# Input projection: affine and norm steps moved later, sums of weights formed in every token group

### What does this kernel compute?

```python
z = (h @ w_in + b_in).astype(F32)                     # (2112, 1024) @ (1024, 4120)
mq, mk, mv, mo, mi, mf, gqkv, gg, gb, ga, hq, hf, hi, hg = split_cols(z)
conv = jax.nn.silu(sum(cw[j] * xc[:, j:j + L] for j in range(CONV_W)))   # gqkv with its history
gq = l2norm(heads(gq, G_HEADS)) * HEAD_DIM ** -0.5    # a * rsqrt(sum(a * a) + eps), per head
gk = l2norm(heads(gk, G_HEADS))
jax.nn.sigmoid(mo); jax.nn.silu(gg); jax.nn.silu(hg)  # output gates
lf = jnp.logaddexp(jnp.log(lb), jnp.log1p(-lb) + jax.nn.log_sigmoid(hf))
kk = (1.0 - lb) * jax.nn.sigmoid(-hf)
```

### What was edited?

The sums are formed in each token group and are neither stored nor loaded. The affine steps go from steps 0 and 1 to steps 2 and 3 of the next unit, and what follows them moves too; the four head sums of a unit go from steps 4, 6, 1, 3 to 6, 1, 3, 5. The setup of constants goes from ahead of the first unit to its last step. GpSimd's stores are put in another order.

```diff
 # SyncE: loads; store_sums is gone
             def load_w(n, i):
-                if i not in steps(n) or (is_fresh(n) and i not in W_PARTS):
+                if i not in steps(n) or i not in W_PARTS:
                     return
                 sp.wait_ge(wlo_ready, count(n - 2, i))
-                if i:
-                    sp.wait_ge(s_out[u], s_stored(n - 2))
-                if i not in W_PARTS or (i == 3 and not is_fresh(n)):
-                    src = d["w_sums_in"][r, :, (WS3, WS1, WS2, WS4).index(W_OF[i])]
-                else:
+                sp.wait_ge(sums, 4 * full(n - 1))
...
 # TensorE
-                    if is_in(n - 2, 0, CHUNK_NORMED) and i in (4, 6):
-                        head_sums(n - 2, 0, i // 6)
-                    if is_in(n - 3, 0, CHUNK_NORMED) and i in (1, 3):
-                        head_sums(n - 3, 1, i // 3)
+                    if is_in(n - 2, 0, CHUNK_NORMED) and i == 6:
+                        head_sums(n - 2, 0, 0)
+                    if is_in(n - 3, 0, CHUNK_NORMED) and i in (1, 3, 5):
+                        head_sums(n - 3, *((0, 1), (1, 0), (1, 1))[i // 2])
 # ScalarE
             def after(m, i):
                 n = m - 1
-                if 0 <= n < UNITS and i < 2 and chunk_of(n, i) is not None:
-                    affine(n, i)
+                if i in (2, 3) and 0 <= n < UNITS and chunk_of(n, i - 2) is not None:
+                    affine(n, i - 2)
...
-                    if i in (2, 4):
-                        conv_square(n, i // 4)
-                    if i == 4:
-                        act.preload_act_table_set(LN_EXP)
-                    if i == 6:
-                        norm_log(n, 0, 0)
+                if is_in(n, 0, CHUNK_NORMED) and i in (4, 6):
+                    conv_square(n, i // 6)
                 n = m - 3
                 if is_in(n, 0, CHUNK_NORMED):
-                    if i in (0, 2, 4):
-                        norm_log(n, *((0, 1), (1, 0), (1, 1))[i // 2])
-                    if i in (3, 5):
-                        norm_root(n, i // 5)
+                    if i == 0:
+                        act.preload_act_table_set(LN_EXP)
+                    if i in (0, 2, 4, 6):
+                        norm_log(n, i // 4, i // 2 % 2)
+                    if i == 3:
+                        norm_root(n, 0)
+                if is_in(m - 4, 0, CHUNK_NORMED) and i == 0:
+                    norm_root(m - 4, 1)
 # VectorE
-                    if is_in(n, r, CHUNK_CONV) and i == (1, 3)[r]:
+                    if is_in(n, r, CHUNK_CONV) and i == (3, 5)[r]:
                         conv_taps(n, r)
...
-                    if i == 4 and n + 2 < UNITS and is_fresh(n + 2) and not is_single(n + 2):
+                    if i == 4 and n + 2 < UNITS and not is_single(n + 2):
                         sums_of(n + 2)
...
+                    if n == 0 and i == PRODUCTS - 1:
+                        dve.memset(share[:], 0.0).then_inc(cst, 1)
...
```

More of the change, by code:

```diff
@@ L433, in project_in @@
         ps = ctx.enter_context(nc.psum_tensor("pin_ps", [P, PRODUCTS + 1, 512], F32))
-        s_out = [S(f"s_out{u}") for u in range(2)]
         w_in = [[S(f"w_in{u}{i}") for i in range(PRODUCTS)] for u in range(2)]
@@ L449, in project_in @@
         rank = lambda n: n % IN_UNITS
-        is_fresh = lambda n: group(n) == 0
         opens_block = lambda n: rank(n) == 0
@@ L459, in project_in @@
         rows = lambda n, r: full(n) if r else n
-        fresh_before = lambda n: full(min(n, IN_UNITS))
         def count(n, i):
             return sum(len(steps(m)) for m in range(n)) + sum(1 for j in steps(n) if j <= i)
-        w_landed = lambda n, i: 16 * sum(1 for m in range(n % 2, n + 1, 2) if m >= 2 and i in steps(m) and (i in W_PARTS or not is_fresh(m)))
-        s_stored = lambda n: 32 * sum(1 for m in range(n % 2, n + 1, 2) if is_fresh(m) and not is_single(m))
+        w_landed = lambda n, i: 16 * sum(1 for m in range(n % 2, n + 1, 2) if m >= 2 and i in steps(m) and i in W_PARTS)
         cell = lambda a, i: a[:, i].rearrange("p (k c) -> p k c", k=KH)
@@ L517, in load_w @@
                 u, r = n % 2, rank(n)
-                if i not in steps(n) or (is_fresh(n) and i not in W_PARTS):
+                if i not in steps(n) or i not in W_PARTS:
                     return
                 sp.wait_ge(wlo_ready, count(n - 2, i))
-                if i:
-                    sp.wait_ge(s_out[u], s_stored(n - 2))
-                if i not in W_PARTS or (i == 3 and not is_fresh(n)):
-                    src = d["w_sums_in"][r, :, (WS3, WS1, WS2, WS4).index(W_OF[i])]
-                else:
-                    o, half = W_PARTS[i]
-                    src = d["w_in"][IN_PAIRS[r][o]].rearrange("p k c -> p (k c)")[:, half * CELL:(half + 1) * CELL]
-                sp.dma_start(wp[:, u, W_OF[i]], src).then_inc(w_in[u][i], 16)
[L530 to L534, removed]
+                sp.wait_ge(sums, 4 * full(n - 1))
+                o, half = W_PARTS[i]
+                src = d["w_in"][IN_PAIRS[r][o]].rearrange("p k c -> p (k c)")[:, half * CELL:(half + 1) * CELL]
+                sp.dma_start(wp[:, u, W_OF[i]], src).then_inc(w_in[u][i], 16)
             def load_x(b, j):
@@ L541, in _ @@
             for n in range(UNITS):
-                if is_fresh(n) and not is_single(n):
-                    store_sums(n)
                 for i in range(PRODUCTS):
@@ L553, in _ @@
             sp.wait_ge(conv_out, 32)
-            for u in range(2):
-                sp.wait_ge(s_out[u], s_stored(UNITS - 2 + (UNITS + u) % 2))
         @block.gpsimd
@@ L573, in store, with store_done, store_row @@
                     pool.dma_start(d["z_s"][:, dst, :], src[:, L(n):GRP_T]).then_inc(sem, 16)
+            def store_done(n, r, chunks):
+                if is_in(n, r, chunks):
+                    pool.wait_ge(done[r], user(n, r) + 1)
+                    store(n, r, chunk_of(n, r) - 1, ra_of(n, r), ra_out[user(n, r) % 2][r])
+            def store_row(n, r):
+                if is_in(n, r, [C_GATE]):
+                    pool.wait_ge(row[r], rows(n + 1, r))
+                    pool.dma_start(d["gz"][:, group(n) * GRP_T:(group(n) + 1) * GRP_T], zr(n, r)[0:4 * MH]
+                                   ).then_inc(z_out[n % 2][r], 16)
+                elif is_in(n, r, CHUNK_RAW):
+                    pool.wait_ge(row[r], rows(n + 1, r))
+                    store(n, r, chunk_of(n, r) - 1, zr(n, r), z_out[n % 2][r])
@@ L575, in _ @@
             for m in range(1, UNITS + 5):
+                store_done(m - 4, 0, CHUNK_NORMED)
                 for r in range(2):
[L577 to L580, removed]
+                    if is_in(m - 2, r, CHUNK_FORGET):
+                        pool.wait_ge(kept[r], before(m - 2, r, CHUNK_FORGET) + 1)
+                        store(m - 2, r, R_HG0 + 2 * r + 1, ra_of(m - 2, r), ra_out[user(m - 2, r) % 2][r])
@@ L581, in _ @@
                 for r in range(2):
[L582 to L607, removed]
+                    if is_in(m - 2, r, CHUNK_FORGET):
+                        pool.wait_ge(done[r], user(m - 2, r) + 1)
+                        store(m - 2, r, R_HG0 + 2 * r, rb[:, r], rb_out[r])
+                store_done(m - 2, 0, CHUNK_GATED)
@@ L608, in _ @@
+                store_done(m - 2, 1, CHUNK_GATED)
+                store_done(m - 4, 1, CHUNK_NORMED)
+                store_done(m - 2, 0, CHUNK_VALUE)
+                store_row(m - 1, 0)
+                store_row(m - 1, 1)
+                store_done(m - 2, 1, CHUNK_VALUE)
             for r in range(2):
@@ L666, in split_w @@
             def split_w(n, i):
-                if is_fresh(n) and W_OF[i] not in (W11, W12, W22):
-                    act.wait_ge(sums, 4 * (fresh_before(n) + 1))
+                if W_OF[i] not in (W11, W12, W22):
+                    act.wait_ge(sums, 4 * (full(n) + 1))
                 else:
@@ L726, in after @@
                 n = m - 1
-                if 0 <= n < UNITS and i < 2 and chunk_of(n, i) is not None:
-                    affine(n, i)
+                if i in (2, 3) and 0 <= n < UNITS and chunk_of(n, i - 2) is not None:
+                    affine(n, i - 2)
                 for r in range(2):
-                    if is_in(n, r, CHUNK_GATED) and i == (3, 4)[r]:
+                    if is_in(n, r, CHUNK_GATED) and i == (4, 6)[r]:
                         gate_sigmoid(n, r)
-                    if is_in(n, r, CHUNK_FORGET) and i == 2:
+                    if is_in(n, r, CHUNK_FORGET) and i == 4:
                         forget_sigmoid(n, r)
-                    if is_in(n, r, CHUNK_FORGET) and i == (3, 4)[r]:
+                    if is_in(n, r, CHUNK_FORGET) and i == 5:
                         if r == 0:
@@ L737, in after @@
                         forget_soft(n, r)
-                if is_in(n, 0, CHUNK_CONV) and i == 5:
-                    conv_sigmoid(n, 0)
                 n = m - 2
-                if is_in(n, 1, CHUNK_CONV) and i == 1:
-                    conv_sigmoid(n, 1)
```

(88 more changed lines are left out.)

### What did one profiled run look like?

The page is one execution under the profiler, slowest core; times in us unless marked ns, Lnnn a source line. Parts: engine busy times, 40 slices in busy tenths (PEclk is TensorE's granted clock), DMA queues, the critical chain, the costliest instruction groups (busy, mean ns, idle before and its releaser), DMA issues. The chain is left out here.

```text
span 3402.6 us, 60590 instructions
## 1 busy us (share of the span) xinstructions
PE 3035.9 (89%) x22297; PEld 2880.5 (85%) x22297; DVE 2640.8 (78%) x4678; ACT 1746.9 (51%) x2996; POOL 867.0 (25%) x1040
## 2 busy tenths in 40 slices
PE   6789899999469999999568969999999999999996
PEld 5789889889358888888456859998999999999996
DVE  5889879879368888888555668889886788767887
ACT  4555656656145555455104445554366745566552
POOL 1012112112166666566200001111221122111121
PEclk8899999999789999999668989999999999999998
DMA  8465656545632222221305646667987688876794
GB/s 300 139 202 176 196 178 193 172 149 163 231 138 94 94 94 94 87 89 47 109 13 188 215 138 221 235 237 210 246 240 258 215 273 228 239 249 223 232 258 143
DMA packets 313313, 613.11 MB, mean 180 GB/s; under 512 B 43458, under 2 KB 136824, under 8 KB 308924
## 3 DMA queue, kind: packets, MB, share of 16 engines
q1 hardware_dynamic: 264220, 488.14, 44.1%
q0 software_dynamic: 46944, 103.33, 10.9%
q10 hardware_dynamic: 1856, 17.77, 1.3%
HBM read 412.40 MB, written 196.72 MB: 179 GB/s over the span
## 5 line engine op out<-in xcount | busy, mean ns | idle before, releaser
L3245 PE MATMUL ff_ps<-ff_x_hi,ff_w_hi 128*128 128x352 f32 x2688 | 874.0, 325 | 33.0 <-DVE ff_x_lo L3378 29.4
L3247 PE MATMUL ff_ps<-ff_x_hi,ff_w_lo 128*128 128x352 f32 x2688 | 867.7, 323 | 0.0
L3246 PE MATMUL ff_ps<-ff_x_lo,ff_w_hi 128*128 128x352 f32 x2688 | 865.1, 322 | 0.0
L3287 ACT ACTIVATE ff_w_hi<-ff_wp 128x512 fp32r<-128x512 f32 x672 | 417.9, 628 | 471.2 <-PE ff_ps L3247 440.5
L3374 DVE TENSOR_TENSOR ff_w_lo<-ff_wp,ff_w_hi 128x512 fp32r<-128x512 f32 x672 | 459.2, 686 | 112.8 <-ACT ff_w_hi L3287 108.7
L3245 PEld LDWEIGHTS ff_ps<-ff_x_hi,ff_w_hi 128*128 128x128 f32 x2688 | 506.3, 188 | 39.3 <-issue 34.8
L3246 PEld LDWEIGHTS ff_ps<-ff_x_lo,ff_w_hi 128*128 128x128 f32 x2688 | 509.1, 189 | 0.0
L3247 PEld LDWEIGHTS ff_ps<-ff_x_hi,ff_w_lo 128*128 128x128 f32 x2688 | 507.0, 189 | 0.0
L629 PE MATMUL pin_ps<-pin_x_hi,pin_w_hi 128*128 128x352 f32 x1392 | 467.4, 336 | 29.5 <-DVE pin_x_lo L812 14.9
L631 PE MATMUL pin_ps<-pin_x_hi,pin_w_lo 128*128 128x352 f32 x1392 | 453.5, 326 | 0.0
L630 PE MATMUL pin_ps<-pin_x_lo,pin_w_hi 128*128 128x352 f32 x1392 | 452.8, 325 | 0.0
(11 more groups left out here) (573 smaller groups left out, 5704.1 us busy)
## 6 DMA issues: line engine op xcount, KB each, us to landing
ff_wp<-in_w_unit SPq DMA_DIRECT2D x320, 256.0 KB, 4.1
ff_wp<-tmp_w_sums SPq DMA_DIRECT2D x256, 256.0 KB, 4.5
in_wp<-in_w_in SPq DMA_DIRECT2D x166, 256.0 KB, 3.4
tmp_f<-ff_st POOLq DMA_DIRECT2D x192, 176.0 KB, 3.8
xp<-tmp_f SPq DMA_DIRECT2D x48, 704.0 KB, 9.1
in_wp<-tmp_w_sums_in SPq DMA_DIRECT2D x128, 256.0 KB, 3.5
tmp_yo<-ff_st POOLq DMA_DIRECT2D x176, 176.0 KB, 5.7
tmp_w_sums<-ff_wp SPq DMA_DIRECT2D x32, 768.0 KB, 6.2
```

The costliest lines, as they stand in the source:

```text
L3245: pe.matmul(dst, wh, xh, start=(k == 0), stop=False)
L3246: pe.matmul(dst, wh, xl, start=False, stop=False)
L3247: mm = pe.matmul(dst, wl, xh, start=False, stop=(k == KH - 1))
L3287: act.activation(w_hi[:, i], wp[:, n % 2, W_OF[i]], ACT.Copy).then_inc(whi_ready, 1)
```

### How fast was the old version?

| what | value |
|---|---|
| time, median of 3 | 3394.71 us |
| the profiled execution | 3404.34 us, span 3402.6 us |
| TensorE matmul busy | 3035.9 us (89%) |
| VectorE busy | 2640.8 us (78%) |
| ScalarE busy | 1746.9 us (51%) |
| GpSimd busy | 867.0 us (25%) |
| input projection in the span | about 75 to 840 us |

### What did the forecast say?

VectorE and TensorE were taken to bind together, with VectorE bounding the two later groups after the change. Terms of -15 + 18 + 6 = +9 us led to 3404 us, range 3374 to 3428.

### Faster or slower?

Change in run time: +1.5%.

The kernel takes 3442.26 us (median of 4 runs, 3439.42 to 3448.28) against 3396.57 before: a ratio of 1.0152, with a 95% interval of 1.0134 to 1.0170. It is 46 us slower.

The account below looks back on a forecast made before the run.

Parts of the forecast that it names:

- The time of one operation: Each added VectorE sum operation was put at 684 to 692 ns, some 2.75 us for four per full unit.
- 44 us of sums: VectorE work added to each later token group, raising it to 260 and 243 us, already the groups' present length.
- 3% of gaps: Floor on VectorE's idle time in the two later groups, giving 268 and 250 us, 18 us lost.
- the 6 us that it charged for other waits: A further loss of 6 us for waits that remain between ScalarE and VectorE.
- its stretches: Three profile windows taken as the token groups, with VectorE busy 222.84 of 255, 215.67 of 258 and 198.69 of 242 us.
- The sum: Net change to the kernel: -15 + 18 + 6 = +9 us.
- 15 us credited to the first group: Gain of 15 us in the first group, whose VectorE work stays, from later affine and shifted norm steps.
- The other side that the prediction named: VectorE never waits, all three groups shrink to its work plus 3%, constants' setup leaves the start: about 3383 us; faster 0.33.

### Why the direction was right and the size was not

**The main cause.** The loss is the time that VectorE spends on sums of weights which two of the three token groups loaded before: 128 more operations of 684 to 692 ns, 88 us. With the sums formed anew and every step left in its old place, the kernel took 3442.34 us, as slow as the full change at 3442.26. With the later steps and the sums loaded again it took 3393.5, against 3392.89 for the kernel before on that chip. With half-width sums, 54 us of added work, the ratio to before was 1.0072 instead of 1.0152. The time of one operation was rightly foreseen from the rows of the kernel before. The Trainium skill, in "VectorE: DVE Perf Modes", in the section on the TRN2 errata, has 691 ns for a float32 addition of two 512-column tensors. The traces agree to 1%, with 685 for the addition and 684 to 692 for the three subtractions. Worked out for 256 columns, its formula gives an estimate of (256 + 151) / 0.96 = 424 ns, and 419 to 425 were measured.

**Right: VectorE's work fills the groups.** The prediction said that 44 us of sums would fill VectorE to about the present length of each of the two later groups. It did: busy time rose by 36 and 42 us, to 247 in each, at the 252 us that the groups had taken.

**Wrong, and most of the miss: "3% of gaps".** The prediction let VectorE be busy 97% of a group from then on, and so priced the two groups at 18 us. Even with the 6 us that it charged for other waits between ScalarE and VectorE, that makes 24. They became 25.1 and 28.2 us longer, 53 in all, with VectorE busy 89% and 88%. TensorE was busy 88% and 89% of them: both engines need most of the time, and they lead in turn. Where a block of tokens begins, VectorE splits inputs and weights and is behind. In the last units of the second group and at the start of the third it has no slack, and TensorE stops. The windows show it, first of the kernel before at the start of its third group; behind the length stand TensorE's matmuls, its weight loads, VectorE, ScalarE, GpSimd, the clock, DMA share and GB/s.

```profile
614.20:618.00 3.80, 3.80 (x25) 3.80 (x25) 3.74 (x6) 3.80 (x6) 0.00 (x0) 1.00 0.23 71
618.00:622.00 4.00, 4.00 (x27) 4.00 (x26) 4.00 (x5) 3.33 (x5) 0.00 (x0) 1.00 0.31 93
```

The kernel after, at the same place:

```profile
646.70:651.00 4.30, 4.24 (x24) 3.69 (x24) 4.30 (x6) 2.31 (x4) 0.00 (x0) 1.00 0.17 63
651.90:654.30 2.40, 2.15 (x12) 1.89 (x12) 2.33 (x4) 0.00 (x0) 0.00 (x0) 1.00 0.18 69
654.30:657.70 3.40, 0.00 (x0) 0.00 (x0) 3.40 (x6) 2.54 (x4) 0.00 (x0) 0.80 0.00 0
657.70:661.70 4.00, 3.95 (x14) 3.98 (x15) 4.00 (x6) 1.49 (x2) 0.43 (x1) 0.50 0.21 70
```

VectorE is full in both. Before, TensorE ran on without a stop; after, it stands for 3.4 us and then runs at half its clock. That first unit of the group took 13.4 us before and 23.1 after, 9.7 of the 53 us. Four units in which TensorE sums the heads' squares grew by 5.8 to 7.2 us each, from 15.6, while two units that had held such sums before fell by 3.1 and 4.3 us. In other stretches VectorE is the one that waits, for products or for ScalarE. By the kernel's buffers it can split weights for one unit ahead at most, so it can't store up that time; no run gave it deeper buffers, so this part is argued and not shown. Its two longest waits in the projection after:

```profile
DVE pin_w_lo L787 <- ACT pin_w_hi L653: 32.5, 54, 6.1
DVE pin_z L936 <- PE pin_ps L611: 30.9, 16, 4.0
```

**Missed: the kernel held the answer.** The first group formed its sums before the change too, and took 272.3 us where the two that loaded them took 251.8 and 251.6. Twice those 20.5 us is 41, close to the 46 measured. That the sums make this difference, and not the start of the projection, was shown when all groups formed them with every step in its old place: they took 272.7, 273.7 and 275.7 us. The prediction read its stretches (85 to 340, 340 to 598, 598 to 840 us) as the groups, and they were not: the first was cut 22 us short, and the difference was gone.

**Missed: stops cost the clock.** Of the 55 us that the projection grew by, 36 are longer stops of TensorE, and 19.5 are the same matmuls taking longer: the granted clock fell from 0.99 to 0.96 in the second group and from 0.97 to 0.94 in the third. The sum held no term for this.

**Wrong: 15 us credited to the first group.** It went from 272.3 to 274.4 us, and the later steps alone moved the kernel by a ratio of 1.0003. ScalarE no longer stands for VectorE in the affine step, as foreseen: 65 us of waiting there became 2. Its affine steps before the change, and after:

```profile
L686 ACT ACTIVATE pin_z<-pin_z,cols 128x704 f32<-128x704 f32 x99 | 95.8, 969 | 74.1 <-DVE pin_z L982 65.0 <-DVE pin_z L985 5.1 <-PE pin_ps L631 3.7
L666 ACT ACTIVATE pin_z<-pin_z,cols 128x704 f32<-128x704 f32 x99 | 95.5, 965 | 16.6 <-PE pin_ps L611 12.9 <-DVE pin_z L948 2.1 <-DVE pin_z L945 1.7
```

But it now stands for 46 us ahead of the square of the head norms, where it stood 2.5 before; with the later steps and the sums loaded again it stood 25.4. With the sums formed in every group but moved behind the silu that this square needs, that wait was 22 us and the kernel took 3427.92 us. That is the part of the loss that order decides; it was not in the prediction at all. The other side that the prediction named, a VectorE that never waits and groups that shrink to its work, did not come about: no group got there.

### What carries over to other kernels?

Where two engines are both busy most of the time (here 81 to 83% and 93 to 94% before the change), work added to one of them need not be paid for out of its idle time: here 88 us cost 46 to 49. That it costs so much because the engines lead in turn over short buffers is the reading of this trace; a run with deeper buffers would test it. If a kernel does a piece of work in one stage and leaves it out in its repetitions, the difference of those stages is a first measure of its price (20.5 us a group here, and 22 to 24 when the work was added alone); measure it between the events that bound the stages, not in round windows. When you delay steps to free one in-order engine, look at which step it then meets first: here that one waited for the same late producer, and nothing was gained.

### What was not expected of the hardware?

After a stop of some 4 us TensorE ran at half its clock, and the same kind of step after a stop of under 1 us did not. In unit 23 of the kernel after, a head sum held TensorE up from 473.6 to 477.6 us. VectorE had formed four sums of weights up to 473.3 us and only then the silu; ScalarE waited 4.3 us for it ahead of the square, and TensorE 4.3 us for the logarithm behind that. The columns are those of the windows above:

```profile
469.20:473.60 4.40, 4.31 (x26) 3.92 (x24) 4.33 (x8) 0.58 (x2) 0.00 (x0) 1.00 0.18 65
473.60:477.60 4.00, 0.00 (x0) 0.00 (x0) 3.57 (x7) 3.47 (x6) 0.00 (x0) 0.73 0.00 0
477.60:479.60 2.00, 1.83 (x4) 1.36 (x5) 0.69 (x1) 0.55 (x2) 0.00 (x0) 0.50 0.39 131
479.60:481.60 2.00, 2.00 (x8) 2.00 (x8) 0.00 (x0) 0.00 (x0) 0.00 (x0) 0.50 0.00 0
481.60:483.60 2.00, 2.00 (x13) 2.00 (x12) 0.70 (x2) 0.84 (x2) 0.00 (x0) 0.83 0.00 0
```

A clock of 0.50 is the lower of the two levels, 1.2 GHz. The product behind the stop took 4.1 us instead of the 2.1 of the product before it, so a stop of 4.3 us (from TensorE's last matmul to its next) cost over 6. In the same unit before the change, where TensorE stood for 0.6 us, the clock stayed at its full level:

```profile
464.40:465.00 0.60, 0.36 (x1) 0.30 (x2) 0.23 (x1) 0.60 (x3) 0.60 (x2) 1.00 0.09 14
465.00:467.30 2.30, 2.30 (x15) 2.19 (x14) 0.69 (x1) 0.88 (x2) 1.90 (x3) 1.00 0.84 239
```

The Trainium skill, in "TensorE: Matmul & The Clock Gate", in the section on HAM oscillation, describes a kernel whose waits for DMA between groups of matmuls let the clock fall again and again. This trace agrees, with 0.50 right after the wait, and here the wait was one on ScalarE, which had waited for VectorE; at the start of the third group it was one on VectorE.
